# A decoder layer on eight cores: the last pair of down blocks of an FFN step moved behind the second up block and the fourth gate block

### Which function is being tuned?

```python
h = rms_norm(x, ffn_norm_g[l])
gu = h @ w_up[l]                       # 1024 -> 2 * 3072
g, u = jnp.split(gu, 2, axis=-1)
g = causal_dwconv(g, ffn_conv_w[l], ffn_conv_b[l])      # 3 taps over positions
x = x + (jax.nn.gelu(g, approximate=True) * u) @ w_down[l]   # 3072 -> 1024
...
return rms_norm(x, final_norm_g)
```

### What was edited?

In each step but the last, the last pair of down blocks (6 and 7) moves on both engines from behind the third gate block to behind the fourth, so that the second up block and the fourth gate block come ahead of it. ScalarE's and GpSimd's queues are as before.

```diff
@@ pe_ffn
                     pe_gate(h, gi, wi, 2)
+                    pe_up(h, gi, wi, 1)
+                    pe_gate(h, gi, wi, 3)
                     if prev is not None:
                         pe_down(h, prev[0], prev[1], 6, 8)
-                    pe_up(h, gi, wi, 1)
-                    pe_gate(h, gi, wi, 3)
...
                 pe_up(h, gi, wi, 2)
@@ dve_ffn
                     dve_conv3(h, gi, wi, 2)
+                    dve_hid(h, gi, wi, 1)
+                    dve_conv3(h, gi, wi, 3)
                     if prev is not None:
                         dve_down(h, prev[0], prev[1], 6, 8)
-                    dve_hid(h, gi, wi, 1)
-                    dve_conv3(h, gi, wi, 3)
...
                 dve_hid(h, gi, wi, 2)
```

### Where does the old version spend its time?

One profiled execution on the slowest core, in us unless ns is written; L12 is line 12 of the kernel. 1 busy time (PEld: TensorE's weight loads), 2 busy tenths in 40 slices (PEclk: granted clock), 3 DMA queues, 4 the chain that ended last, 5 costly groups with the idle time before them and its releaser, 6 DMA issues.

```text
span 1500.2 us, 24419 instructions; the slowest of 8 cores (1496.4 to 1500.2 us)
## 1 busy us (share of the span) xinstructions
PE 1294.4 (86%) x7756; PEld 718.0 (48%) x7756; DVE 912.5 (61%) x1635; ACT 656.6 (44%) x1073; POOL 259.6 (17%) x454
## 2 busy tenths in 40 slices
PE   2988889787887299998699968999999999999884
PEld 1544444344443155554456545545555555555452
DVE  2457678775555644454466665766666666666665
ACT  0577786654555232232445443333333333333432
POOL 4222246532220700000100002001010010100111
PEclk7989998999999599999899999999999999999997
DMA  7767731201100291005300005005023050500025
GB/s 111 108 88 113 112 59 24 39 8 24 24 1 1 61 249 29 1 5 81 57 2 1 1 1 78 7 1 85 1 34 51 1 85 1 85 1 1 34 57 135
DMA packets 36683, 69.70 MB, mean 46 GB/s; under 512 B 1616, under 2 KB 27344, under 8 KB 34384
## 3 DMA queue, kind: packets, MB, share of 16 engines
q0 software_dynamic: 30416, 51.19, 22.8%
q1 hardware_dynamic: 6144, 16.95, 4.0%
HBM read 110.93 MB, written 8.39 MB: 80 GB/s over the span
## 4 chain that ended last, share of the span: by engine, by line
PE 64%; DVE 14%; issue 9%; ACT 9%; POOL 2%; DMA 1%; DVEq 1%; ACTq 0%; POOLq 0%
PE ps L220 56%; PE ps L395 2%; DVE R L1493 2%; ACT R L1446 1%; DVE R L1496 1%; DVE WS L622 1%; DVE X L608 1%; PE ps L1009 1%; DMA WS<-w_in 1%; DVE R L1506 1%; ACT R L1452 1%; PE ps L457 1%; PE ps L406 1%; ACT WS L1175 1%; DVE X L1521 1%
## 5 line engine op out<-in xcount | busy, mean ns | idle before, releaser
L220 PE MATMUL ps<-R,WS 128*128 128x410 bf16 (+2 forms) x3584 | 684.2, 345 | 68.6 <-DVE X L1514 14.3
L220 PEld LDWEIGHTS ps<-R,WS 128*128 128x128 bf16 x3584 | 346.7, 99 | 373.5 <-issue 119.2
L220 PE MATMUL ps<-WS 128*128 128x410 bf16 x1388 | 254.2, 339 | 23.2 <-DVE WS L925 23.1
L220 PEld LDWEIGHTS ps<-WS 128*128 128x128 bf16 x1388 | 136.2, 98 | 132.4 <-issue 27.5
L1443 ACT ACTIVATE R<-ps 128x410 f32<-128x410 f32 x120 | 61.4, 512 | 297.6 <-PE ps L220 297.6
L1493 DVE SCALAR_TENSOR_TENSOR R<-R,pvs 128x410 f32<-128x410 f32 x120 | 77.4, 645 | 158.0 <-ACT R L1446 149.3
L1514 DVE TENSOR_TENSOR X<-ps,X 128x410 f32<-128x410 f32 x240 | 129.0, 576 | 2.6 <-PE ps L220 1.2
L220 PE MATMUL ps<-R 128*128 128x512 bf16 (+3 forms) x424 | 106.4, 368 | 8.6 <-DVE R L1283 4.5
L1323 POOL COPY R<-R 128x2 f32<-128x2 f32 x96 | 22.4, 233 | 395.5 <-ACT R L1443 395.5
L1496 DVE SCALAR_TENSOR_TENSOR R<-R,pvs 128x410 f32<-128x410 f32 x120 | 77.5, 646 | 13.2 <-DVE R L1493 0.9
L513 ACT ACTIVATE X<-ps,sm 128x512 f32<-128x512 f32 (+2 forms) x68 | 44.8, 659 | 91.1 <-PE ps L457 90.4
(11 more groups left out here) (185 smaller groups left out, 1561.4 us busy)
## 6 DMA issues: line engine op xcount, KB each, us to landing
WS<-w_up POOLq DMA_DIRECT2D x24, 512.0 KB, 11.9
X<-xor SPq DMA_DIRECT2D x5, 1640.0 KB, 23.4
R<-xpt POOLq DMA_DIRECT2D x8, 1024.0 KB, 10.6
y<-X SPq DMA_DIRECT2D x8, 820.0 KB, 6.2
WS<-w_down POOLq DMA_DIRECT2D x6, 1024.0 KB, 20.7
WS<-w_in POOLq DMA_DIRECT2D x8, 512.0 KB, 14.6
xsreg<-xpt POOLq DMA_DIRECT2D x4, 1024.0 KB, 10.6
WS<-w_kv POOLq DMA_DIRECT2D x8, 512.0 KB, 14.7
```

Source lines behind the costliest of these rows:

```text
L220: ins = h.matmul(out, l, r, start=(i == 0), stop=(i == len(pairs) - 1))
```

### How long did it take before?

| | before |
|---|---|
| median of 3 runs | 1502.79 us (1501.55 to 1503.55) |
| the profiled execution's own time | 1501.77 us |
| its span on the slowest core (cores: 1496.4 to 1500.2) | 1500.2 us |
| busy over the span: TensorE / VectorE / ScalarE / GpSimd | 86% / 61% / 44% / 17% |
| busy in 1150 to 1200 us (FFN): TensorE / VectorE / ScalarE | 48.63 / 31.89 / 17.43 us of 50 |
| granted TensorE clock in each 50 us from 950 to 1400 us | 1.00 |
| mean of one L1514 add / L1506 product / L1452 gelu | 576 / 575 / 545 ns |

### Did it help?

Run time went down by 1.1%.

The changed kernel takes 0.9888 of the time before, 95% interval 0.9864 to 0.9912: 1485.17 and 1486.49 us where before stood at about 1503 us, so about 16.8 us less (13 to 20 by the interval). The other four of its six executions were disturbed by a lower clock on one die, as two of the six of the kernel before were, and are left out. The forecast was 1489.3 us in a range of 1485.5 to 1494.5; the result, about 1486.0 us by the ratio, lies at the low end of it.

A forecast was written before the change was run, and what follows sets the result against it. The prediction took TensorE to bound the FFN, with one stall per step; 0.46 us times 25 steps (11.5 us) plus about 2 us from two late steps made 13.5 us, giving 1489.3 us, range 1485.5 to 1494.5.

The forecast's parts named there:

- The stall closes, with only 0.2 us to spare.: Before each FFN step's first down block: last product ready for TensorE at 5.4 us behind the gate block, TensorE arriving at 5.6.
- two adds of VectorE ahead of the last products: In VectorE's queue: two adds of 0.58 us get ahead of the last two products, whose end comes at about 5.1 us.
- The wait at the fifth down block moves to the fourth rather than being added.: Among an FFN step's down blocks: the fourth waits about 0.17 us for its bank's add, absorbing the fifth's 0.17 us.
- Two late steps, "about 2 us" from GpSimd's norm factors.: In two late steps TensorE waits 1.25 us for GpSimd's norm factors; the gate block 1.4 us further ahead gives about 2 us.
- The sum, 13.5 us: Whole kernel: 11.5 us from the stall in the FFN steps and about 2 us from the two late steps, together 13.5 us.
- the term of 0.46 us a step: Stall before the first down block in FFN steps: 0.46 us gained per step, times 25, is 11.5 us.
- The rival, that TensorE without pauses is granted a lower clock.: On TensorE: one 37.5 us slice at half clock costs about 19 us, ending near 1508 us; chance of slower 0.03.
- over 97% busy: TensorE in the kernel before: clock 1.00 throughout at over 97% busy, stated within the lower-clock rival.

### Why was the prediction right, and where its sum fell short?

**The main cause.** In the kernel before, TensorE stood still once in each FFN step, in front of the first down block, which waits for the last product of the step before. That product hangs on the step's fourth gate block through ScalarE, VectorE, ScalarE and VectorE again. It ended 4.4 us behind that block and TensorE could start 0.24 us later, but TensorE had only 4.2 us of other matmuls, which leaves a stall of 0.47 us. The change puts the last pair of down blocks, 1.40 us, into that gap. TensorE's waits on the product fell from 10.9 us in 26 to 0.2 us in one, a step from a mean of 17.58 us to 17.01 (over the same 23 steps), and the kernel by 1.1% (ratio 0.9888, 0.9864 to 0.9912). With nothing moved, but 0.43 us cut out of that chain by leaving out most of one convolution tap, the kernel took 0.9935 of its time (0.9919 to 0.9950) and those waits fell to 0.5 us: the length of the chain against the matmuls that cover it is the cause, and not the place of the blocks as such.

**"The stall closes, with only 0.2 us to spare."** Right. The forecast put the last product's end 5.1 us behind the fourth gate block and TensorE's arrival at 5.6; the trace after has 5.06 and 5.60, and as TensorE could have started at 5.30, 0.30 us to spare. The cost that it counted, two adds of VectorE ahead of the last products, is real: with VectorE's new order alone the kernel took 1.0091 of its time (1.0075 to 1.0107) and a step 0.57 us more. So the two halves of the change must go together.

**"The wait at the fifth down block moves to the fourth rather than being added."** Right in what it does: each step still has one run of 1.73 us in place of 1.56, now in the second pair of down blocks, at 1097.43. The place of before was misread: the wait stood in the middle of the third pair, at the sixth down block and not the fifth. The sum does not hang on it.

**Two late steps, "about 2 us" from GpSimd's norm factors.** Right in kind, and low: from start to start the two waits were worth 2.8 us. The waits, shown as 1.25 and 1.21 us, vanished, and with the change in these two steps alone the kernel took 0.9984 (0.9975 to 0.9993), 2.4 us less. GpSimd runs the factors behind its copy for the fourth gate block, so bringing that block forward brings them forward as well.

**The sum, 13.5 us, was 3.3 us short of the measured 16.8.** The step that was mis-sized is the term of 0.46 us a step. It was read from steps with the shortest stall, 0.31 us idle. In the kernel before the 23 steps from 992.62 to 1396.91 us took 17.58 us on average, not 17.45: ten of the idle times in front of the first down block were longer, 0.39 to 0.73 us, and their excess over 0.31 adds up to 2.6 us. The chain of waits of before, at the longest of them and then at a usual one (start us, length us):

```profile
1146.73 0.32 issue
...
1151.11 0.39 issue
...
1164.69 0.07 issue
...
1168.71 0.24 issue
```

In the longest, 0.32 us of "issue" (time in which the engine waited for nothing that the profile shows) lie between the fourth gate block and ScalarE's copies where the usual step has 0.07, and 0.39 us between the last product and TensorE where it has 0.24. That makes 0.40 of its 0.42 us above the usual; where such delays come from stays open. In the kernel after none of them reached TensorE through the product: the same 23 steps, 992.38 to 1383.69 us, took 17.01 us on average, about 16.98 each but for two with a stall on an add (0.19 and 0.38 us). So the gain there was 0.57 us a step, 13.0 us, against 10.6 by the forecast's term. The other term that was low is that of the two late steps: from there to the end 3.4 us were gained and not 2.

**The rival, that TensorE without pauses is granted a lower clock.** It did not come true in the steady stretch: from 1042.28 to 1127.18 us five steps took 84.90 us, 16.98 each, and the clock reads 9 in tenths, the highest digit. (The forecast's "over 97% busy" for the kernel before is a little high: 48.27 of 50 us in 1050 to 1100.) It did come true once, in small: at 978 us, told below, a dip took back 1.65 us on the profiled slowest core, a tenth of the gain. The dip is also why the range held. Without it the slowest core would have been core 5, which had no dip and whose span is 1.3 us shorter; by that estimate the time would have been about 1484.7 us, under the low end of 1485.5. That the terms that were too small and the dip pulled against each other is luck.

In all, the trace after differs from that of before by +0.4 us up to the FFN, −0.6 us in the steps up to 992 us (with the dip in it), −13.0 us over the 23 steps and −3.4 us from there to the end: −16.6 us. Slower matmuls that cost 1.6 us lie behind 1424 us in both kernels, and cancel.

That the end of a matmul run is modelled mattered for the sum: a run of 8 is shown as 1.56 us, but the next starts 1.40 us after its start. So 0.31 us of shown idle was 0.47 us of lost time. The Trainium skill, "Perfetto Trace Analysis", section "Tensor Engine Instruction (MATMUL, LD_WEIGHTS)", says that the profiler estimates this end from instruction size and an SBUF delay rather than observing it. So lost time behind matmuls is better taken from start to start, and the traces bear this out: the waits shown fell by 10.7 us on the product and 2.5 us on GpSimd, in 27 places; with 0.16 us for each this is 17.5 us, less the dip of 1.65 us 15.9 us, close to the 16.6 us between the spans (the waits on the adds fell by a further 1.1 us), where the 10.7 and 2.5 us alone would leave 5 us unexplained.

### What carries over to other kernels?

Where an in-order engine waits once per step for a result that it caused itself, count what it has to do between cause and use, in starts, and compare it with the length of the chain; independent work moved into that gap gains up to the stall and nothing beyond (half the move, 0.70 us of cover against a stall of 0.47 us, gave 14.7 of the 16.8 us). The queue of the engine that computes the result has to be reordered with it, at a price that must be counted (0.57 us a step here), and what a third engine runs behind the same step, here the norm factors, moves as well. Take the size of a stall from the mean over all steps, since a chain with no reserve passes on every small delay, and a reserve of 0.3 us swallowed nearly all of them. And look at the granted clock where a pause went: here it took back 1.65 us.

### What did the runs show of the hardware?

**A clock that dipped where a pause had gone.** After the stall of 2.18 us in the step at 977 us, cores 1, 2, 3, 4 and 6 of the changed kernel show a granted clock of 0.83 to 0.92 in 970 to 980 us, while cores 0, 5 and 7 show 1.00. Busy time by engine, granted clock, DMA share and GB/s in 970 to 980 us on core 4, first after and then before the change:

```profile
970.00:980.00 10.00, 7.82 (x41) 4.00 (x40) 9.79 (x18) 2.74 (x5) 0.87 (x2) 0.92 0.01 2
```

```profile
970.00:980.00 10.00, 6.87 (x39) 3.53 (x38) 8.70 (x16) 3.97 (x8) 1.17 (x2) 1.00 0.00 1
```

The runs of TensorE ahead of that stall and behind it on core 4, and the one behind it on core 0:

```profile
958.25 16.98 PE L220 MATMUL ps<-R,WS 128*128 128x410 bf16 x96 [1.30 <-DVE X L1514]
977.41 30.71 PE L220 MATMUL ps<-R,WS 128*128 128x410 bf16 x164 [2.18 <-DVE X L1514]
```

```profile
970.80 29.06 PE L220 MATMUL ps<-R,WS 128*128 128x410 bf16 x164 [2.18 <-DVE X L1514]
```

The same 164 matmuls took 30.71 us with the dip and 29.06 without it, 1.65 us. On core 4 about ten of them start 0.34 us apart in place of 0.17 to 0.18, which is the lower of the clock's two levels (1.2 and 2.4 GHz). The kernel with most of one convolution tap left out (the short tap) and the one with a single down block moved show the longer run too (30.76 and 30.72 us). The same place in the kernel before, on its slowest core:

```profile
958.56 13.47 PE L220 MATMUL ps<-R,WS 128*128 128x410 bf16 x76 [1.97 <-DVE X L1514]
972.70 3.66 PE L220 MATMUL ps<-R,WS 128*128 128x410 bf16 x20 [0.66 <-DVE R L1506]
978.84 13.47 PE L220 MATMUL ps<-R,WS 128*128 128x410 bf16 x76 [2.48 <-DVE X L1514]
```

Here the stall is longer, 2.48 us, and yet all eight cores ran at 1.00 from 970 to 990 us. Over all runs, the dip shows on five of eight cores of the changed kernel, on all eight with the short tap and on six with one down block moved. It shows on none of the eight before, with VectorE's order changed alone, or with the change in the two late steps alone. The last three are the kernels that still pause 0.66 to 0.88 us for the product at about 972 us; in the first three that pause is gone, or down to 0.23 us, and the one ahead of it, at about 958 us, is shorter too (1.30 us after, 1.54 with the short tap, 1.97 before). So the dip goes with the shorter pauses, as the forecast's rival had it. Why it does, and why it spares some cores, stays open: no run changed these pauses alone.
